# The final scaling of the last pass on one engine instead of three

## The chip, the cores and the metric

The kernel runs on the 8 cores of one Trainium2 chip, one program on all of them. The metric is the device time in microseconds of the slowest core. Four sequences of 4096 positions are each shared by two cores: an even core works on the first part of a sequence, an odd core on the rest, after a prefix that brings it the state of the scan.

## The reference

```python
h = rms_norm(x, norm_w[l])
proj = h @ w_in[l]
u, v, z_a = proj[..., :o1], proj[..., o1:o2], proj[..., o2:o3]
z_b, xbc, dt_raw = proj[..., o3:o4], proj[..., o4:o5], proj[..., o5:o6]
gate_logits = proj[..., o6:].reshape(b, s, N_BRANCH, D_MODEL)
y_a = gmlp_spatial_gating(u, v, z_a, ...)
y_b = ssd_branch(z_b, xbc, dt_raw, ...)
branch_d = jnp.einsum('bsne,ned->bsnd', jnp.stack([y_a, y_b], axis=2), w_branch[l])
merged = jnp.sum(jax.nn.sigmoid(gate_logits + b_gate[l]) * branch_d, axis=2)
x = x + merged @ w_out[l]
...
return rms_norm(x, final_norm_w)   # x * rsqrt(mean(x*x) + 1e-5) * final_norm_w
```

The change concerns the last line: the product of each element with its position's factor and its channel's weight.

## The kernel before

Channels lie on the 128 partitions, positions along the free axis. A core works through its positions in passes of 512 or 640; the even cores have four passes, the odd ones four of prefix and three main ones of 640. All engines follow one schedule of units, sorted by a nominal time, and TensorE's products with 2048-wide weight blocks fill most of it. At the end of a pass the output projection `o` gives 16 tiles of 128 channels (d = 0 to 15): VectorE adds the residual into `xnew`, ScalarE squares the tile, VectorE adds up the squares, TensorE sums them over the partitions, and ScalarE makes the factor `frs` of each position from them (unit `rf`). Then come the 16 units `fo`, which multiply each tile by `frs` and by its column of weights, and SyncE stores the tiles in the order of d. In the last pass nothing follows them; there every third tile (d = 2, 5, 8, 11, 14) is multiplied by its weights on ScalarE ahead of `frs`, and by `frs` on GpSimd, the other eleven by both on VectorE.

Of the kernel before, what the change touches and what calls it, by code (L numbers as in the profile page):

```python
# [389 lines left out]
def _build(known):  # L390
# [11 lines left out]
    with ExitStack() as es:  # L402
# [114 lines left out]
            return (homes[d] if p == h.last else xnew[:, d, :])[:, 0:h.n(p)]  # L517

        def fo_by_pool(h, p, d):
            return p == h.last and d % 3 == 2  # L520

        def residual_place(h, p, d):
            place = residual[d] if d < NRS else homes[d] if p == h.last else homes[d - NRS]
# [3 lines left out]
        def sync(e, h):  # L527
# [10 lines left out]
            for u in h.sched:  # L538
# [27 lines left out]
                elif u[0] == "as":  # L566
                    _, p = u
                    e.wait_ge(*at("at0", p, h.ls(p)))
                    e.dma_start(out=rows_of(h, p), in_=gmx[0:32, 0:h.n(p)]).then_inc(*on("as", p, by=16))
                elif u[0] == "br":  # L570

                    _, p, g = u
                    if g:
                        e.wait_ge(*at("sm", p, g - 1))
                    else:
                        e.wait_ge(*at("as", p))
                        if h.early(p):
                            e.wait_ge(*at("mg", p - 1, 15))
                    rows4 = rows_of(h, p)[4 * g:4 * g + 4, :]
                    e.dma_start(out=decv(h, p), in_=rows4.unsqueeze(0).broadcast_to([128, 4, h.n(p)])).then_inc(  # L580
                        *on("br", p, g, by=16))
                elif u[0] == "fo":
                    _, p, d = u
                    e.wait_ge(*at("fp" if fo_by_pool(h, p, d) else "fo", p, d))
                    o = h.ocol[p] + d * h.n(p)
                    e.dma_start(out=out_d[:, o:o + h.n(p)], in_=fo_place(h, p, d)).then_inc(
                        *on("out%d" % (d % 4), p, d, by=16))
# [4 lines left out]
        def gpsimd(e, h):  # L592
# [36 lines left out]
            for d in range(16):  # L629
                if fo_by_pool(h, h.last, d):  # L630
                    if d < 3:
                        e.wait_ge(*at("rf", h.last))
                    e.wait_ge(*at("fw", d))
                    place = fo_place(h, h.last, d)
                    e.tensor_tensor(out=place, in0=place, in1=frs[:, 0:h.n(h.last)], op=ALU.mult).then_inc(
                        *on("fp", h.last, d))
# [222 lines left out]
        def scalar(e, h):  # L859
            for u in h.sched:  # L860
# [66 lines left out]
                elif k == "ev":  # L927
# [44 lines left out]
                    elif n == "gz":  # L972
                        e.wait_ge(*at("pj", p, n, i, s))
                        if i >= 2:
                            e.wait_ge(*at("ga", p, i - 2))
                        elif h.early(p):
                            e.wait_ge(*at("xn", p - 1, 1, h.ls(p - 1)))
                        e.activation(out=gz[:, i % 2, lo:hi], in_=src, func=AF.Silu).then_inc(*on("gs", p, i, s))  # L978
                    elif n in ("g0", "g1"):
                        hf = int(n[1])  # L980
                        e.wait_ge(*at("pj", p, n, i, s))
                        e.wait_ge(*(at("mg", p, i - 2) if i >= 2 else at("sm", p, 7)))
                        e.activation(out=gat[:, i % 2, hf, lo:hi], in_=src, func=AF.Sigmoid,  # L983
                                     bias=cols[:, C_BG + 16 * hf + i:C_BG + 16 * hf + i + 1], scale=1.0).then_inc(
                            *on("gt", p, n, i, s))
                    elif n == "o" and last:
                        w = h.n(p)
                        e.wait_ge(*at("xn", p, i, s))
                        if i >= 5:
                            e.wait_ge(*at("na", "o", p, i - 4))  # L990
                        elif i in (2, 3):
                            e.wait_ge(*at("yf", p, 6, h.ls(p)))
                        elif i:
                            e.wait_ge(*(at("nx", p + 1, 15) if p < h.last else at("yn", p, 7, h.ls(p))))
                        else:
                            e.wait_ge(*at("yo", p, 7, 1))
                        if fo_by_pool(h, p, i):
                            e.activation(out=fo_place(h, p, i), in_=xnew[:, i, 0:w], func=AF.Identity,
                                         scale=cols[:, C_FW + i:C_FW + i + 1]).then_inc(*on("fw", i))
                        e.activation(out=(fsq[i % 4] if i else nacc["o"])[:, 0:w], in_=xnew[:, i, 0:w],  # L1000
                                     func=AF.Square).then_inc(*on("fsq", p, i))
# [560 lines left out]
```

## Time and profile before

| | |
|---|---|
| time, median of 3 runs | 2959.41 us (2957.93 to 2961.72) |
| the profiled execution | 2961.13 us, span 2959.6 us (slowest core, core 3) |
| spans of even cores | 2835.7 to 2840.3 us |
| spans of odd cores | 2954.8 to 2959.6 us |
| TensorE busy in the span | 2866.4 us, 97% |
| VectorE, ScalarE, GpSimd busy | 1575.9, 1364.7, 348.5 us |
| last product of the output projection ends | about 2931.2 us |
| `frs` ready | about 2935.8 us |

Times within the span count from its start. A row of a group of instructions gives line, engine, operation, tiles, shapes and count, then the busy time in us and the mean of one in ns. `SPq` is SyncE's issuing of transfers. The odd cores set the time; the even ones end more than 100 us earlier.

### The profile page before, as it was taken

The page shows a single profiled execution, that of the slowest core. Times are in us where ns is not written, and L with a number is a line of the kernel's source. Part 1 is how long each engine was busy: PE and PEld are TensorE (multiplying, and loading weights), DVE is VectorE, ACT ScalarE, POOL GpSimd, SP SyncE. Part 2 cuts the span into 40 slices and gives each one's busy share as a digit, 9 for nine tenths or more (in the row PEclk, how much of TensorE's full clock was granted, in tenths as well). Part 3 has the DMA queues.
Part 4 walks back from the last instruction along what each step waited for, and adds up shares of the span by engine and source line. Part 5 has one row for each costly group of instructions (what it writes and reads, how often), then busy time and mean ns, then how long its engine had stood idle before and what let it go on. Part 6 is the DMA issues. An engine that isn't in the chain of part 4 may idle for free.

```text
span 2959.6 us, 60334 instructions; the slowest of 8 cores (2835.7 to 2959.6 us)
## 1 busy us (share of the span) xinstructions
PE 2866.4 (97%) x21390; PEld 1957.6 (66%) x21390; DVE 1575.9 (53%) x2600; ACT 1364.7 (46%) x2875; POOL 348.5 (12%) x652
## 2 busy tenths in 40 slices
PE   7999999999999999999999999999999999999996
PEld 2444577566777777776667777777766677777774
DVE  4977877567665221256676662212566766511124
ACT  5576575665764211136657642111366576411111
POOL 2111111011011111110111111111101111111111
PEclk9999999999999999999999999999999999999998
DMA  9988956678787988889787779888886777777883
GB/s 213 203 134 172 189 94 118 112 138 151 123 135 121 160 157 138 145 153 197 133 147 128 136 121 159 160 139 139 160 195 132 151 127 138 118 121 126 167 143 108
DMA packets 124428, 429.23 MB, mean 145 GB/s; under 512 B 13952, under 2 KB 14208, under 8 KB 121056
## 3 DMA queue, kind: packets, MB, share of 16 engines
q0 software_dynamic: 90000, 327.33, 67.9%
q1 hardware_dynamic: 34128, 97.96, 11.3%
q8 instruction: 181, 2.97, 0.4%
q14 instruction: 119, 0.97, 0.1%
HBM read 736.54 MB, written 15.97 MB: 254 GB/s over the span
## 4 chain that ended last, share of the span: by engine, by line
PE 82%; DVE 7%; issue 4%; DMA 3%; ACT 3%; DVEq 0%; SPq 0%; ACTq 0%; POOLq 0%
PE ps L696 71%; PE ps L717 6%; DVE sb_cacc L1268 2%; DMA sb_ybuf<-x_all 2%; DMA sb_ring<-wn 1%; PE ps L833 1%; PE ps L783 1%; DVE sb_vm L1151 1%; DVE sb_hT L1151 0%; DVE sb_xdec L1286 0%; DMA sb_dec<-acd 0%; DVE sb_H L1311 0%; PE ps L821 0%; PE ps L798 0%; DVE sb_scT L1352 0%
## 5 line engine op out<-in xcount | busy, mean ns | idle before, releaser
L696 PE MATMUL ps<-sb_hT,sb_ring 128*128 128x384 bf16 (+2 forms) x11520 | 1686.0, 305 | 16.3 <-DVE sb_gz L1237 6.4
L696 PEld LDWEIGHTS ps<-sb_hT,sb_ring 128*128 128x128 bf16 x11520 | 1117.8, 98 | 503.5 <-issue 30.5
L597 POOL DMA_DIRECT2D sb_ring<-wn x624 | 330.4, 531 | 2551.5 <-PE ps L696 2171.4
L1268 DVE SCALAR_TENSOR_TENSOR sb_cacc<-sb_xpre,sb_cols,sb_cacc 128x640 f32<-128x640 f32 (+1 forms) x576 | 479.3, 833 | 235.0 <-ACT sb_cacc L965 193.7
L696 PE MATMUL ps<-sb_ybuf,sb_ring 128*128 128x256 bf16 (+1 forms) x3072 | 425.1, 299 | 0.0
L1243 DVE TENSOR_TENSOR sb_dec<-sb_dec,ps 128x384 f32<-128x384 f32 x192 | 93.6, 487 | 613.6 <-PE ps L696 613.6
L696 PE MATMUL ps<-sb_vm,sb_ring 128*128 128x256 bf16 (+2 forms) x2688 | 409.7, 312 | 0.7 <-ACT sb_gmx L885 0.4
L983 ACT ACTIVATE sb_dec<-ps,sb_cols 128x384 f32<-128x384 f32 x192 | 100.7, 528 | 618.9 <-PE ps L696 618.8
L696 PEld LDWEIGHTS ps<-sb_ybuf,sb_ring 128*128 128x128 bf16 x3072 | 300.6, 98 | 116.7
L696 PEld LDWEIGHTS ps<-sb_vm,sb_ring 128*128 128x128 bf16 x2688 | 262.7, 98 | 131.3 <-issue 4.6
L717 PE MATMUL ps<-sb_ring,sb_hT 128*128 128x512 bf16 x960 | 218.5, 381 | 7.7 <-DVE sb_vst L1401 6.2
L965 ACT ACTIVATE sb_cacc<-ps,sb_cols 128x256 f32<-128x256 f32 (+2 forms) x312 | 206.7, 663 | 0.0
L962 ACT COPY sb_xpre<-ps 128x256 f32<-128x256 f32 (+2 forms) x312 | 143.7, 461 | 125.7 <-PE ps L696 125.0
L717 PEld LDWEIGHTS ps<-sb_ring,sb_hT 128*128 128x128 bf16 x960 | 92.8, 98 | 114.1 <-issue 15.0
L1077 ACT ACTIVATE sb_dec<-sb_dec,sb_acum 128x128 f32<-128x128 f32 x480 | 150.4, 392 | 0.1
L941 ACT ACTIVATE sb_szb<-ps 128x384 bf16<-128x384 f32 x96 | 41.5, 433 | 127.5 <-PE ps L696 127.4
L1030 ACT ACTIVATE sb_xTg<-sb_cacc 128x640 bf16<-128x640 f32 (+1 forms) x112 | 76.2, 690 | 45.6 <-DVE sb_cacc L1268 44.0
L1315 DVE TENSOR_TENSOR sb_H<-sb_H,ps 128x256 f32<-128x256 f32 x152 | 64.0, 421 | 61.1 <-PE ps L793 35.4
L978 ACT ACTIVATE sb_gz<-ps 128x384 f32<-128x384 f32 x96 | 41.7, 434 | 116.9 <-PE ps L696 100.3
L1311 DVE TENSOR_TENSOR sb_H<-sb_H,sb_edec 128x256 f32<-128x256 f32 x152 | 63.4, 417 | 50.5 <-ACT sb_Hbf L1052 50.5
L1286 DVE TENSOR_TENSOR sb_xdec<-ps,sb_w 128x512 bf16<-128x512 bf16 x144 | 89.3, 620 | 0.2 <-issue 0.2
L1370 DVE SCALAR_TENSOR_TENSOR sb_yac<-sb_xTg,sb_cols,ps 128x384 f32<-128x384 bf16 (+1 forms) x96 | 48.1, 542 | 67.8 <-PE ps L833 67.8
(197 smaller groups left out, 2158.1 us busy)
## 6 DMA issues: line engine op xcount, KB each, us to landing
sb_ring<-wn POOLq DMA_DIRECT2D x624, 512.0 KB, 6.8
sb_dec<-acd SPq DMA_DIRECT2D x24, 1280.0 KB, 10.9
sb_ybuf<-x_all SPq DMA_DIRECT2D x48, 256.0 KB, 11.2
sb_ybuf<-x_all SPq DMA_DIRECT2D x32, 320.0 KB, 13.3
out<-sb_ybuf SPq DMA_DIRECT2D x32, 320.0 KB, 13.4
sb_xpre<-x_all SPq DMA_DIRECT2D x13, 320.0 KB, 7.6
sb_cacc<-x_all SPq DMA_DIRECT2D x12, 320.0 KB, 5.4
sb_xTg<-x_all SPq DMA_DIRECT2D x10, 320.0 KB, 7.9
```

What stands on the lines that cost most here:

```text
L597: e.dma_start(out=ring[:, i % NSLOT, :], in_=wn[block_of(name, n)]).then_inc(*on("w%d" % (i % NSLOT), h.weights[i], by=16))
L696: m = e.matmul(pb(b, 0, hi - lo), lhsT=wv[:, kc, :], rhs=rhs[kc][:, lo:hi], start=(kc == 0), stop=(kc == 15))
L717: m = e.matmul(pb(b), lhsT=hT(h, p)[:, kc, c * 128:(c + 1) * 128], rhs=wv[:, kk, :], start=(kc == 0), stop=(kc == 15))
L962: e.copy(out=xpre[:, c, 3 + lo:3 + hi], in_=src).then_inc(*on("xc", *v, s))
L965: e.activation(out=cacc[:, m % NCA, lo:hi], in_=src, func=AF.Identity, bias=cols[:, C_CB + ci:C_CB + ci + 1], scale=cols[:, C_CW + 96 + ci ...
L983: e.activation(out=gat[:, i % 2, hf, lo:hi], in_=src, func=AF.Sigmoid, bias=cols[:, C_BG + 16 * hf + i:C_BG + 16 * hf + i + 1], scale=1.0) ...
L1030: e.activation(out=dst, in_=cacc[:, h.conv_at[v] % NCA, 0:w], func=AF.Silu).then_inc(*on("si", *v))
L1077: m = e.activation(out=decv(h, p)[:, hl, cs], in_=decv(h, p)[:, hl, cs], func=AF.Relu, bias=acum[:, c, 4 * g + hl:4 * g + hl + 1], scale=-1.0)
L1243: e.tensor_tensor(out=gat[:, i % 2, hf, lo:hi], in0=gat[:, i % 2, hf, lo:hi], in1=src, op=ALU.mult).then_inc(*on("bm", p, n, i, s))
L1268: e.scalar_tensor_tensor(out=cacc[:, m % NCA, 0:w], in0=xpre[:, m % NCV, t:t + w], scalar=cols[:, C_CW + 32 * t + ci:C_CW + 32 * t + ci + ...
L1286: e.tensor_tensor(out=xdec[:, cq, :].rearrange("p c (h n) -> p c h n", h=4), in0=xtk, in1=bc(w2[:, cq, hg], 64), op=ALU.mult).then_inc(*on ...
L1315: e.tensor_tensor(out=H[:, g, :], in0=H[:, g, :], in1=pb(h.bank[("st", p, g, c // 2)][0], c % 2 * 256, c % 2 * 256 + 256), op=ALU.add).the ...
```

## The change

The function that tells which tiles go by GpSimd now always says no:

```diff
         def fo_by_pool(h, p, d):
-            return p == h.last and d % 3 == 2
+            return False
```

It is asked in four places. ScalarE's copy, GpSimd's multiplication and SyncE's wait for it no longer occur, and VectorE does all sixteen:

```python
# ScalarE, with the square of tile i of the last pass
if fo_by_pool(h, p, i):
    e.activation(out=fo_place(h, p, i), in_=xnew[:, i, 0:w], func=AF.Identity,
                 scale=cols[:, C_FW + i:C_FW + i + 1]).then_inc(*on("fw", i))
...
# GpSimd, after its last weight load
for d in range(16):
    if fo_by_pool(h, h.last, d):
        if d < 3:
            e.wait_ge(*at("rf", h.last))
        e.wait_ge(*at("fw", d))
        place = fo_place(h, h.last, d)
        e.tensor_tensor(out=place, in0=place, in1=frs[:, 0:h.n(h.last)], op=ALU.mult).then_inc(
            *on("fp", h.last, d))
...
# SyncE
e.wait_ge(*at("fp" if fo_by_pool(h, p, d) else "fo", p, d))
...
# VectorE
elif k == "fo" and not fo_by_pool(h, *u[1:]):
    ...
    e.scalar_tensor_tensor(out=fo_place(h, p, d), in0=xnew[:, d, 0:w], scalar=cols[:, C_FW + d:C_FW + d + 1],
                           in1=frs[:, 0:w], op0=ALU.mult, op1=ALU.mult).then_inc(*on("fo", p, d))
```

## Rows read from the trace of the kernel before

**Rows 1.** Groups of instructions from 2930 us on: busy us, mean ns, idle before.

```profile
L635 POOL TENSOR_TENSOR sb_szb<-sb_szb,sb_yrs 128x640 f32<-128x640 f32 x1 | 2.1, 2108 | 0.0
...
L1450 DVE SCALAR_TENSOR_TENSOR sb_Hbf<-sb_ybuf,sb_cols,sb_yrs 128x640 f32<-128x640 f32 x1 | 0.9, 871 | 0.0
```

**Rows 2.** Timeline of the last stretch: start us, us, engine, line, operation.

```profile
2935.97 4.11 DVE L1450 SCALAR_TENSOR_TENSOR sb_cacc<-sb_ybuf,sb_cols,sb_yrs 128x640 f32<-128x640 f32 x2 [4.20 <-ACT sb_yrs L1134]
...
2938.29 2.90 SPq L586 DMA_DIRECT2D out<-sb_cacc  x3
...
2952.79 0.75 SPq L586 DMA_DIRECT2D out<-sb_Hbf  x1
```

**Rows 3.** Transfers, 2930 to 2960 us in 40 slices; issues with median us to landing.

```profile
GB/s 0 0 0 0 0 22 0 0 11 44 11 0 324 124 147 386 352 239 198 0 328 396 191 386 389 386 393 386 386 397 386 386 389 416 41 0 0 11 0 0
...
out<-sb_cacc SPq DMA_DIRECT2D x3, 320.0 KB, 2.4
...
out<-sb_Hbf SPq DMA_DIRECT2D x1, 320.0 KB, 3.9
```

## The prediction

> The kernel is bound by TensorE nearly everywhere, but the change acts after TensorE's last product. There the end is set by a short tail: VectorE and GpSimd scale sixteen tiles, SyncE issues one 320 KB store for each in order, and the span ends some 3 us after the last store lands.
>
> In this tail VectorE does eleven tiles and GpSimd five. While GpSimd works, VectorE's first two tiles take 4.11 us together, about 2.05 us each [rows 2]; its last tile, with GpSimd finished, takes 0.871 us, although the stores are then flowing [rows 1, 3]. GpSimd needs 2.1 us for a tile [rows 1]. So I read GpSimd's work as what slows VectorE: the pair finishes about two tiles in 2.1 us, while VectorE alone would finish almost two and a half.
>
> The change gives VectorE sixteen tiles at 0.87 us, 13.9 us in all. Starting at 2935.97 it ends near 2949.9; the last store is issued some 0.2 us later, as at the first tile (end 2938.06, issue 2938.29), near 2950.1, instead of 2952.79 [rows 2]. The second limit is the transfers: at 386 GB/s 327,680 bytes take 0.85 us, so they just keep up with VectorE and no backlog grows [rows 3]. Before, the first stores were late and the last ones queued: the last landed 3.9 us after its issue, the first ones in 2.4 [rows 3]. With 2.4 the last lands near 2952.5 instead of 2956.7, a gain of 4.2 us. ScalarE's five copies are off the path: its last action ahead of the final norm belongs to tile 15, which has no copy.
>
> The strongest way to a slower kernel: VectorE's first five tiles are slow for another reason than GpSimd, so that the five added tiles simply come on top, 5 x 0.87 = 4.4 us, and it takes 2964 us.
>
> I predict 2955.2 us, 0.14% faster than 2959.41, 8 times in 10 between 2951.8 and 2957.8. Chances: faster by over 0.2%, 0.15; within 0.2%, 0.80; slower by over 0.2%, 0.05.

## The result and the profile after

| | before | after |
|---|---|---|
| time, median of 22 runs each, taken in turn | 2961.78 us | 2957.52 us |
| span of the profiled execution, slowest core | 2959.6 us (core 3) | 2954.0 us (core 3) |
| tail of the four odd cores: first scaling on VectorE to the end of the span | 23.52 to 23.63 us, mean 23.57 | 19.55 to 19.93 us, mean 19.76 |
| VectorE's last scaling ends, from the first one's start | 15.09 us | 12.83 us |
| last store issued, from the same start | 16.82 us | 12.89 us |

The ratio of the times is 0.9985, 95% interval 0.9978 to 0.9992: faster by 0.15%, some 4.4 us, with 2.4 to 6.5 us in the interval. Four runs before and six after took 2 to 17% longer than the rest; the ratio leaves them out, the medians of the table don't. The tail is the sharper measure. It is the span of a core less the start of its first scaling: for core 3 before 2959.6 - 2935.97 = 23.63 us [rows 2]. It became 3.8 us shorter, and differs by 0.1 us between the odd cores of before and by 0.4 us between those of after, while its start varies by several us: it lay between 2931.28 and 2935.97 on the four odd cores before, between 2931.89 and 2934.25 after. The 5.6 us between the two spans are therefore 3.9 us of tail and 1.7 us of an earlier start, which is within what the start differs between cores of one run.

First the timeline of the tail after the change, on core 3 (start us, us, engine, line, operation), the answer to [rows 2]:

```profile
2934.25 2.47 DVE L1450 SCALAR_TENSOR_TENSOR sb_cacc<-sb_ybuf,sb_cols,sb_yrs 128x640 f32<-128x640 f32 x3 [4.19 <-ACT sb_yrs L1134]
2935.21 1.92 SPq L586 DMA_DIRECT2D out<-sb_cacc  x3
2936.64 2.47 DVE L1450 SCALAR_TENSOR_TENSOR sb_xpre<-sb_ybuf,sb_cols,sb_yrs 128x640 f32<-128x640 f32 x3
...
2945.40 0.88 DVE L1450 SCALAR_TENSOR_TENSOR sb_xdec<-sb_ybuf,sb_cols,sb_yrs 128x640 f32<-128x640 f32 x1
...
2946.20 0.88 DVE L1450 SCALAR_TENSOR_TENSOR sb_Hbf<-sb_ybuf,sb_cols,sb_yrs 128x640 f32<-128x640 f32 x1
...
2947.14 0.66 SPq L586 DMA_DIRECT2D out<-sb_Hbf  x1
```

Three tiles take 2.47 us where two took 4.11. An instruction is recorded with 0.88 us, but the next one starts 0.80 us after it (2945.40, 2946.20): sixteen tiles take 15 x 0.80 + 0.88 = 12.9 us. In the kernel before the distance was the same once GpSimd had finished:

```profile
2948.60 0.87 DVE L1450 SCALAR_TENSOR_TENSOR sb_BTg<-sb_ybuf,sb_cols,sb_yrs 128x640 f32<-128x640 f32 x1
...
2949.39 0.87 DVE L1450 SCALAR_TENSOR_TENSOR sb_CTg<-sb_ybuf,sb_cols,sb_yrs 128x640 f32<-128x640 f32 x1
2950.19 0.87 DVE L1450 SCALAR_TENSOR_TENSOR sb_Hbf<-sb_ybuf,sb_cols,sb_yrs 128x640 f32<-128x640 f32 x1
```

The last store is issued 0.06 us after its tile is ready; before, it was issued 1.73 us after VectorE had ended, 15.09 us from the start.

The groups by shape answer to [rows 1], and the transfers from 2925 to 2955 us (slices of 0.75 us, then the issues with their median us to landing) to [rows 3]:

```profile
L1450 DVE SCALAR_TENSOR_TENSOR sb_cacc<-sb_ybuf,sb_cols,sb_yrs 128x640 f32<-128x640 f32 x3 | 2.5, 878 | 4.2 <-ACT sb_yrs L1134 4.2
...
L1450 DVE SCALAR_TENSOR_TENSOR sb_Hbf<-sb_ybuf,sb_cols,sb_yrs 128x640 f32<-128x640 f32 x1 | 0.9, 875 | 0.0
```

```profile
GB/s 0 0 0 0 0 0 0 0 0 22 0 0 11 22 96 338 376 396 390 379 389 396 393 404 369 386 297 393 382 390 396 393 396 68 10 0 11 0 0 11
...
out<-sb_cacc SPq DMA_DIRECT2D x3, 320.0 KB, 2.9
out<-sb_xpre SPq DMA_DIRECT2D x3, 320.0 KB, 3.4
out<-sb_xTg SPq DMA_DIRECT2D x2, 320.0 KB, 4.2
...
out<-sb_Hbf SPq DMA_DIRECT2D x1, 320.0 KB, 4.0
```

The stores now run without a gap, at 369 to 404 GB/s from the third slice of the stream on, but for one with 297; before, the first ten slices of the stream had 0, 124, 147, 198 GB/s among them [rows 3]. The time to landing, from a store's issue to its completion, grows from 2.9 to 4.2 us within the first eight stores and then stays between 3.6 and 4.2: a backlog. At 386 GB/s the sixteen stores are 16 x 0.85 = 13.6 us of transfers, more than VectorE's 12.83, and the last lands 4.0 us after its issue: the transfers, and not VectorE's last tile, now set the end.

The chain of waits tells whether ScalarE's copies mattered (start us, us, what). Before:

```profile
2904.99 26.20 PE ps L696 x193
...
2935.06 0.75 ACT sb_yrs L1134
```

After:

```profile
2899.85 29.63 PE ps L696 x219
...
2933.34 0.74 ACT sb_yrs L1134
```

From the end of the last product to the end of the final factor it is 2935.81 - 2931.19 = 4.62 us before and 2934.08 - 2929.48 = 4.60 us after. The copies were off the path.

### The profile page after: what moved, and what is told of

It is laid out like the page before. It is cut to its first block, busy times and chain, and to the rows that moved or that the text cites. A ratio compares the mean times of both kernels' runs of the same rounds, so it can differ in the third digit from the quotient of the medians.

```text
span 2954.0 us, 60323 instructions; the slowest of 8 cores (2835.4 to 2954.0 us)
## 1 busy us (share of the span) xinstructions
PE 2865.4 (97%) x21390; PEld 1957.8 (66%) x21390; DVE 1573.6 (53%) x2605; ACT 1361.3 (46%) x2870; POOL 338.9 (11%) x647
## 4 chain that ended last, share of the span: by engine, by line
PE 81%; DVE 7%; issue 4%; DMA 3%; ACT 3%; DVEq 0%; SPq 0%; ACTq 0%; POOLq 0%
PE ps L696 71%; PE ps L717 6%; DVE sb_cacc L1268 2%; DMA sb_ybuf<-x_all 2%; DMA sb_ring<-wn 1%; PE ps L833 1%; DVE sb_vm L1151 1%; PE ps L783 1%; DVE sb_xdec L1286 1%; DVE sb_hT L1151 0%; DVE sb_H L1311 0%; ACT sb_cacc L965 0%; PE ps L821 0%; DVE sb_scT L1352 0%; DMA sb_dec<-acd 0%
```

## Why did GpSimd's tiles cost time? Four runs

The theory (A): GpSimd's reading slows VectorE, and SyncE, which stores in tile order, holds GpSimd's finished tiles back behind VectorE's late ones. Rivals: the order alone; or VectorE's slow start had another reason.

### e1_order: the kernel before, stores in the order in which tiles are finished

```diff
                 elif u[0] == "fo":
                     _, p, d = u
+                    if p == h.last:
+                        d = (2, 0, 5, 1, 8, 3, 11, 4, 14, 6, 7, 9, 10, 12, 13, 15)[d]
...
-            for d in range(12, 16):
+            for d in (10, 12, 13, 15):
```

> The kernel before, with GpSimd's third and ScalarE's copies as they were; only the order in which SyncE stores the last pass's tiles is changed from 0 to 15 to the order in which they are finished (2, 0, 5, 1, 8, 3, 11, 4, 14, 6, 7, 9, 10, 12, 13, 15). Measure: the tail, from the start of VectorE's first scaling to the end of the span, on the four odd cores; it is 23.52 to 23.63 us before and 19.55 to 19.93 us after the change. Theory A (VectorE slowed by GpSimd; its late tiles hold up the stores behind them): VectorE still ends 15.1 us after its first scaling began, but the stores no longer wait for a VectorE tile while a GpSimd tile lies finished; with one store per 0.85 us behind the finishing times of the trace the last ends 2.2 us earlier, so the tail is 21.2 to 21.6 us, about half of the gain. Rival B (the order alone costs the time, the slow pace does not matter): 19.5 to 20.0 us. Rival C (only VectorE's last tile counts): 23.3 to 23.7 us.

Measured: tail 21.12 to 21.25 us (mean 21.19, at the lower edge of theory A's 21.2 to 21.6), VectorE's end still at 15.09 us, last store issued at 15.17. The time was 0.9987 of before (0.9975 to 0.9999), which can't be told from the 0.9985 of the change; the tail can. What the order held back is seen at tile 5, the third of `sb_xpre`. In the kernel before GpSimd had it ready at 2937.51 + 1.89 = 2939.40, by its timeline:

```profile
2937.51 1.89 POOL L635 TENSOR_TENSOR sb_xpre<-sb_xpre,sb_yrs 128x640 f32<-128x640 f32 x1
```

The issues of its stores, by tile (duration ns min/median/max, first and last start us):

```profile
L586 SPq DMA_DIRECT2D out<-sb_xpre x3: 332/333/383, 2942.2 to 2944.7; - x3
```

Tile 5, the last of the three, was issued at 2944.7, 5.3 us after it was ready. In this run's timeline, on core 5, it follows at once, 0.08 us after 2936.51 + 1.89:

```profile
2936.51 1.89 POOL L637 TENSOR_TENSOR sb_xpre<-sb_xpre,sb_yrs 128x640 f32<-128x640 f32 x1
...
2938.48 0.33 SPq L588 DMA_DIRECT2D out<-sb_xpre  x1
...
2949.20 0.87 DVE L1452 SCALAR_TENSOR_TENSOR sb_Hbf<-sb_ybuf,sb_cols,sb_yrs 128x640 f32<-128x640 f32 x1
...
2950.14 0.33 SPq L588 DMA_DIRECT2D out<-sb_Hbf  x1
```

So the order was worth 23.57 - 21.19 = 2.4 us of the gain of 3.8. The last store now follows VectorE's last tile within 0.1 us, so the other 1.4 us needed VectorE's work to end sooner. Both rivals of the expectation fall: the order brings neither the whole gain nor nothing.

### e2_beside: the kernel after, with GpSimd multiplying tiles of its own

```diff
-            for d in range(16):
-                if fo_by_pool(h, h.last, d):
-                    ...
+            w = h.n(h.last)
+            spare = [gmx[:, 0:w], cbs[:, 0:w], e2[:, 0, 0:w], e2[:, 1, 0:w], yac[:, 0, 0:w]]
+            e.wait_ge(*at("rf", h.last))
+            for i, place in enumerate(spare):
+                e.tensor_tensor(out=place, in0=gz[:, 0, 0:w], in1=gz[:, 1, 0:w], op=ALU.mult).then_inc(*on("px", i))
```

> The kernel after the change, VectorE scaling all sixteen tiles, and beside it five multiplications of two 128x640 fp32 tiles on GpSimd, started by the same event, that read and write tiles nobody else uses (they add nothing to the result). Theory A (GpSimd's reading slows VectorE, whatever the tiles): VectorE's first five tiles take about 2.07 us each, the other eleven 0.80, its last one ends 19 us after the first began instead of 12.8, the tail is 25 to 26.5 us and the kernel about 6 us slower than after the change, some 2 us slower than before. Rival B (the first VectorE tiles were slow for the shared tile of factors, for the stores or for the start of the stage): VectorE at 0.80 us per tile throughout, tail 19.5 to 20.0 us.

Measured: tail 25.30 to 25.59 us, VectorE's end at 19.22 us; the time 1.0001 of before (0.9989 to 1.0012). The tail is 5.7 us longer than after the change and 1.9 us, or 0.06%, longer than before, which the interval holds. The timeline on core 3:

```profile
2933.37 1.53 POOL L633 TENSOR_TENSOR sb_gmx<-sb_gz 128x640 f32<-128x640 f32 x1 [34.12 <-ACT sb_yrs L1131]
2933.40 6.33 DVE L1447 SCALAR_TENSOR_TENSOR sb_cacc<-sb_ybuf,sb_cols,sb_yrs 128x640 f32<-128x640 f32 x3 [4.19 <-ACT sb_yrs L1131]
2934.87 2.11 POOL L633 TENSOR_TENSOR sb_cbs<-sb_gz 128x640 f32<-128x640 f32 x1
...
2941.08 2.10 POOL L633 TENSOR_TENSOR sb_yac<-sb_gz 128x640 f32<-128x640 f32 x1
...
2944.59 1.67 DVE L1447 SCALAR_TENSOR_TENSOR sb_xTg<-sb_ybuf,sb_cols,sb_yrs 128x640 f32<-128x640 f32 x2
...
2951.75 0.87 DVE L1447 SCALAR_TENSOR_TENSOR sb_Hbf<-sb_ybuf,sb_cols,sb_yrs 128x640 f32<-128x640 f32 x1
```

Nothing but GpSimd's five multiplications was added, on tiles that VectorE neither reads nor writes, and VectorE's first three tiles take 6.33 us instead of 2.47. GpSimd's steps are 2.07 us: three of them lie between 2934.87 and 2941.08. VectorE's are about as long: its fourth tile starts 2939.65 - 2933.40 = 6.25 us after its first. Once GpSimd has ended (2943.18), two VectorE tiles take 1.67 us. The rival is out: VectorE is slow although GpSimd doesn't touch the tile of factors, and without GpSimd's work it is fast at the same start. ScalarE's copies, which this kernel leaves out, aren't needed for the slow pace either.

The stores' issues with their median us to landing, once the tiles come every 0.80 us here:

```profile
out<-sb_xTg SPq DMA_DIRECT2D x2, 320.0 KB, 3.0
...
out<-sb_Hbf SPq DMA_DIRECT2D x1, 320.0 KB, 3.2
```

Over these last ten stores the time to landing stays between 3.0 and 3.3 us.

### e3_late and e4_memset: GpSimd alone, and GpSimd only writing

The tiles in `spare` are those of the run above, and so are the removed lines. Each of these two kernels has one execution, read on its four odd cores.

```diff
...
+            e.wait_ge(*at("fo", h.last, 15))
+            for i, place in enumerate(spare[0:3]):
+                e.tensor_tensor(out=place, in0=gz[:, 0, 0:w], in1=gz[:, 1, 0:w], op=ALU.mult).then_inc(*on("px", i))
```

> The kernel after the change, with three of the same GpSimd multiplications, but only once VectorE has finished its sixteenth tile (they add nothing to the result). Theory A, with the two engines taking turns: a turn of both took 2.07 us and VectorE alone needs 0.80, so GpSimd alone should need about 1.27 us per multiplication; VectorE keeps 0.80 us per tile and the tail stays 19.5 to 20.0 us, since GpSimd ends before the stores do. Rival (GpSimd itself needs 2.1 us, and both merely run slower together): 2.1 us per multiplication.

Measured: VectorE's end at 12.83 us, tail 19.98 to 20.15 us. The groups by shape on GpSimd, on core 1:

```profile
L633 POOL TENSOR_TENSOR sb_gmx<-sb_gz 128x640 f32<-128x640 f32 x1 | 1.5, 1530 | 47.1 <-DVE sb_Hbf L1447 47.1
L633 POOL TENSOR_TENSOR sb_cbs<-sb_gz 128x640 f32<-128x640 f32 x1 | 1.5, 1525 | 0.0
```

Alone GpSimd needs 1.5 us, neither the 1.27 that theory A expected of it nor the rival's 2.1. So it is slowed beside VectorE as well, but less: by 0.6 us a tile, VectorE by 1.27. The tail, 20.05 us on average, is 0.3 us longer than after the change and in part above the 20.0 that was expected; GpSimd's work costs mainly when it overlaps VectorE's.

```diff
...
+            e.wait_ge(*at("rf", h.last))
+            for i in range(16):
+                if i >= 5:
+                    e.wait_ge(*at("px", i - 5))
+                e.memset(spare[i % 5], 0.0).then_inc(*on("px", i))
```

> The kernel after the change, with sixteen GpSimd memsets of 128x640 fp32 beside VectorE's sixteen tiles, started by the same event, about 0.57 us each by the kernel's own memset of 128x2048 (1.81 us), some 9 us in all (they add nothing to the result). If what VectorE collides with is GpSimd's reading of its inputs, VectorE stays at 0.80 us per tile and the tail at 19.5 to 20.0 us. If any work of GpSimd slows VectorE, writes included, VectorE's tiles in the first 9 us are slower than 0.80 us and the tail is longer, by up to 6 us.

Measured: the memsets ran until 9.16 us after VectorE's first start, and VectorE ended at 12.82 us. The timeline on core 7:

```profile
2933.16 0.63 POOL L635 MEMSET sb_gmx<- 128x640 f32 x1 [34.09 <-ACT sb_yrs L1133]
2933.21 2.47 DVE L1449 SCALAR_TENSOR_TENSOR sb_cacc<-sb_ybuf,sb_cols,sb_yrs 128x640 f32<-128x640 f32 x3 [4.19 <-ACT sb_yrs L1133]
```

Three VectorE tiles again take 2.47 us: GpSimd writing beside it does nothing to its pace. Whether it is the reading or the multiplying of GpSimd that VectorE collides with, these runs don't separate, since a memset does neither. The tail was 19.85 to 20.51 us, on average 0.4 us longer than after the change, partly above what was expected. VectorE's end didn't move, so that lies behind it, in the stores or after them. The run with GpSimd idle until VectorE's end had 0.3 us more too, so memsets beside VectorE aren't needed for it; the cause stays open.

## Why the prediction was right

The main cause of the gain is shown: two-input multiplications on GpSimd slowed VectorE so much that the two engines together finished tiles more slowly than VectorE alone. VectorE needs a new 128x640 tile every 0.80 us by itself, and about 2.07 us while GpSimd multiplies; GpSimd adds one tile in those 2.07 us. So the pair made a tile per 1.04 us, and VectorE's eleven tiles ended 15.09 us after the start of the first; after the change it does all sixteen in 12.83. Adding five GpSimd multiplications on unrelated tiles to the changed kernel brought the slow pace back (three VectorE tiles in 6.33 us instead of 2.47; the tail, from VectorE's first scaling to the end of the span, 25.4 us instead of 19.8); sixteen memsets on GpSimd in the same place did not (2.47 us).

The Trainium skill says the same of the operands on its page "SBUF — State Buffer", section "Who interferes with whom": a VectorE instruction with two inputs in SBUF contends with a GpSimd instruction that reads SBUF, and not with one that only writes. The runs agree on both halves, 2.07 us a tile beside GpSimd's multiplications against 0.80 beside its memsets; no run here tried a VectorE instruction with one such input, or parted GpSimd's reading from its multiplying.

Point by point:

- That GpSimd's work slows VectorE: right. It was read from two rows only, a slow pair of tiles while GpSimd was busy and a fast tile after it; that left open whether the start of the stage was slow by itself. The run with unrelated GpSimd work closes this, and with it the forecast's way to a slower kernel, five more tiles on top for another reason.
- That VectorE would need 16 x 0.87 = 13.9 us: 1.1 us too much; it took 12.83. The 0.87 us of a row include about 0.08 us in which the next instruction has already started; the distance between starts, 0.80 us, is what counts in a series, and the rows of the timeline before the change showed it (starts at 2948.60, 2949.39 and 2950.19). The step of 0.2 us from a tile's end to its store's issue was too long as well: the forecast took half of the pair's 4.11 us for the first tile, but that tile ended at 2938.22, 0.07 us before its store was issued, and after the change the last store went 0.06 us after its tile.
- That the transfers just keep up with VectorE, so that the last store lands 2.4 us after its issue: wrong. The last one landed 4.0 us after its issue. Tiles come every 0.80 us and a store takes 0.85 us at 386 GB/s, so the transfers fall behind, and they set the end of the tail; but by 0.05 us a store that is 0.8 us over all sixteen. The time to landing grew by more, and early: from 2.9 to 4.2 us within the first eight stores, and no further. With GpSimd's unrelated multiplications added, the last ten tiles came at the same 0.80 us, and their stores landed in 3.0 to 3.3 us. So the pace alone doesn't explain the 4.0; the rest stays open. The last store was issued 3.9 us earlier relative to the start of the scaling, more than the 2.7 us that were forecast, and landed no sooner after its issue than before. The two errors, 1.2 us too late at the issue and 1.6 us too early at the landing, nearly cancelled: 4.2 us forecast, 3.8 us measured in the tail. That the size came out so close is in part luck.
- That ScalarE's copies were off the path: right. From the last product to the final factor it took 4.62 us before and 4.60 us after.
- That before the change the first stores are late and the last ones queue: right, but the forecast put it down to VectorE's pace alone; the order of the stores was the larger part. With the old division of the work, but the stores issued in the order in which tiles were finished, the tail fell from 23.6 to 21.2 us. So 2.4 of the 3.8 us came from finished GpSimd tiles that lay behind VectorE's slow ones (the second of them lay 5.3 us), and 1.4 us needed VectorE to end earlier. Both parts go back to the slow pace. An estimate from the paces alone: VectorE's four tiles ahead of that one would be ready after 3 x 0.80 + 0.87 = 3.3 us, and GpSimd's second after 2 x 1.5 = 3.0, so hardly anything would have lain.

The predicted 2955.2 us stood against a measured 2957.52, because the kernel before itself came out 2.4 us higher in the larger set of runs (2961.78 instead of 2959.41); the difference, 0.14% forecast and 0.15% measured, is what the argument was about.

## What to carry to other kernels

Before giving VectorE's two-input work partly to GpSimd, compare VectorE's pace alone with the pace of both together, from start to start of successive instructions: here 0.80 us per tile against two tiles in 2.07 us, so that help was a loss. When several engines produce what one queue sends off in a fixed order, a late tile of the slow producer holds back the finished ones behind it; here sending in the order of completion was worth 2.4 us without any other change. Once VectorE alone does the work, the stores' 13.6 us of transfers are longer than its 12.83, so by these numbers a still faster VectorE would gain little. To judge some us at the end of a run of 3 ms, measure from an event at the start of the tail: the four odd cores of one run agreed on it within 0.1 to 0.7 us, while the whole time moved by more than the effect.

## What the runs showed of the hardware that was not expected

- Strict turns would give 0.80 + 1.49 = 2.29 us for a tile of each engine (1.49 us is GpSimd's distance from start to start when alone); measured were 2.07 us, so some 0.2 us of the two still overlap. Which part of an instruction that is, no run shows.
- GpSimd's first multiplication took 1.53 us beside VectorE, as long as alone (1.53), although in the kernel before VectorE's first instruction had started 0.04 us earlier. VectorE's first tile bore the whole delay: its store was issued 2.32 us after its start in the kernel before, against 0.96 us after the change.
- A backlog of stores shows at the issuing queue. After the change issuing one took 0.33 us early in the stream and up to 1.07 us in its middle (duration ns min/median/max):

```profile
L586 SPq DMA_DIRECT2D out<-sb_xpre x3: 332/332/332, 2937.6 to 2939.2; - x3
...
L586 SPq DMA_DIRECT2D out<-sb_scT x2: 398/734/1070, 2943.2 to 2944.4; - x2
```
